# Expert down matrices loaded as four rows a partition, with strided columns in the gate and up products

## The chip, the cores and the metric

The kernel runs on one core of a Trainium2 chip. The metric is the device time of one execution in microseconds (us), taken as the median of several runs. Beside the timed runs there is one profiled execution, from which all rows of the trace below are taken.

## The reference, cut to what matters

A backbone of two layers over 256 latent tokens and 256 context tokens of width 1024. Each layer has three token mixers, whose results are merged and projected, and then a mixture of experts. Only the experts matter here: 16 of them with an inner width of 512, two chosen for each token within its best group of four.

```python
def grouped_moe(h, router_w, router_b, w_gate, w_up, w_down):
    ...                                  # scores, best group, two experts a token
    for e in range(N_EXPERTS):           # 16
        he = jax.nn.silu(h @ w_gate[e]) * (h @ w_up[e])      # (tokens, 512)
        out = out + combine[..., e:e + 1] * (he @ w_down[e]) # (tokens, 1024)
```

`w_gate[e]` and `w_up[e]` are 1024 x 512, `w_down[e]` is 512 x 1024, all fp32, so each matrix is 2 MB and an expert 6 MB. Layer 0 runs the experts over all 512 tokens, layer 1 over the 256 latent ones.

## The kernel before

**Phases.** Each layer runs projections, mixers, branch and gate products, the output projection with the router, and then the experts. The two expert phases lie at about 660 to 931 us and 1347 to 1564 us of the span. The order of all work is written out by hand, engine by engine, and held together by semaphores.

**Capacities.** Experts are ranked by the number of their tokens, and each rank has a fixed capacity (`CAPS`, L49): in layer 0 seven ranks of 96 tokens, one of 128 and eight of 64; in layer 1 eleven of 64 and five of 32. Tokens beyond the capacities go through extra loops, guarded by a condition, that don't run for these inputs. `token_pieces` (L141) cuts a capacity into pieces of 128, 64 or 32 tokens. A piece of width `wid` has `n = 128 / wid` groups side by side on the array: the token rows are the stationary operand, each group gets its own share of the weight columns, and its results land in its own `wid` partitions of PSUM. The 512 hidden features of a piece so become `512 / n` columns over 128 partitions.

**One expert on TensorE** (the loop from L1726): gate(i), from L1738; in some rounds a small product that lists the tokens of a later expert; in layer 1 the sum of the results of i-2 (L1684); the hidden values of i-1 turned (L1646); up(i), from L1754; the token rows of i+1 turned (L1626); in some rounds the slot marks turned (L1671); down(i-1), L1656. Gate and up are both the matmul at L1638. ScalarE takes the silu of the gate result (L2146), VectorE multiplies it with the up result (L2817) and later keeps the turned hidden values (L2807).

**Rows of the contraction.** The gate and up matrices are loaded with eight neighbouring rows of 512 floats in a partition (`(p k)`, L273), 16 KB in one run. The down matrix is loaded in one of two ways. For capacities 64 and 128 (`in_pairs`, L864) a partition gets two pairs of neighbouring rows, runs of 8 KB (`pairs_v`, L276); for 96 and 32 it gets rows p, p + 128, p + 256 and p + 384, runs of 4 KB (`down_v`, L275). The down product needs the hidden features in the same order over partitions as the rows of its matrix. For 64 and 128 VectorE makes it: its multiply writes with a stride of 128 elements (L2814 to L2816). For 96 and 32 no reordering is needed.

**Loads.** SP issues all weight loads of the experts from one queue (L1119 to L1129): behind gate(i) the gate matrix of i + 3, behind up(i) its up matrix, behind down(i-1) the down matrix of i + 1 in layer 0 and i + 2 in layer 1. Each waits for the product that frees its buffer. GpSimd gathers the token rows of the next expert with an indirect DMA (L2969), and ScalarE stores the results of layer 0 except for its last three experts (L2132).

Of the kernel before, what the change touches and what calls it, by code (L numbers as in the profile page):

```python
# [17 lines left out]
ALU = mybir.AluOpType  # L18
# [6 lines left out]
P = 128  # L25
D = 1024
KD = D // P
# [17 lines left out]
KF = FE // P  # L45
# [6 lines left out]
WAYS = ((3, 3, 2), (3, 3, 3))  # L52
# [209 lines left out]
def trunk(nc, x, c, ctx, c_ctx, w_ada, b_ada, norm_mix_g, norm_ffn_g, w_in, diff_lambda, diff_subln_g,  # L262
# [9 lines left out]
    out_v = w_out.rearrange("l (k p) (h c) -> l h p k c", p=P, c=COLS)  # L272
    gate_v = w_exp_gate.rearrange("l e (p k) c -> l e p k c", p=P)  # L273
    up_v = w_exp_up.rearrange("l e (p k) c -> l e p k c", p=P)
    down_v = w_exp_down.rearrange("l e (k p) c -> l e p k c", p=P)  # L275
    pairs_v = w_exp_down.rearrange("l e (h p j) c -> l e p h (j c)", p=P, j=2)  # L276
    list_d = nc.dram_tensor("slot_tokens", (TOK * EXPERTS, 1), I32, kind="Internal").ap()
    h_d = nc.dram_tensor("moe_rows", (TOK, D), F32, kind="Internal").ap()
    y_d = nc.dram_tensor("moe_results", (TOK * EXPERTS, D), F32, kind="Internal").ap()
# [5 lines left out]
    with ExitStack() as stack:  # L285
# [169 lines left out]
        ps = stack.enter_context(nc.psum_tensor("ps", [P, 8, 512], F32))  # L455
# [373 lines left out]
        def expert_slot(s, k):  # L829

            return ring[:, 2 * s * TILE:2 * (s + 1) * TILE].rearrange("p (k c) -> p k c", k=k)
# [29 lines left out]
        def cap_of(l, i):  # L861
            return CAPS[l][RUN[l][i]]

        def in_pairs(cap):  # L864

            return cap in (64, P)

        def on_chip(l, i):

            return EXPERTS - CHIP[l] <= i < EXPERTS  # L870
# [99 lines left out]
        def _(sp):  # L970
# [20 lines left out]
            def expert_tile(l, i, j, e):  # L991

                at = 0
                for part in expert_parts(l, i, j):
                    k = part.shape[1]
                    if j == 2 and in_pairs(cap_of(l, i)):
                        to, of = part.rearrange("p (h j) c -> p h (j c)", j=2), pairs_v[l, e][:, at // 2:(at + k) // 2, :]
                    else:
                        to, of = part, (gate_v, up_v, down_v)[j][l, e][:, at:at + k, :]
                    sp.dma_start(to, of).then_inc(expert_in[i % WAYS[l][j]][j], 16)  # L1000
                    at += k

            def mod_row(l, cond, m, dst, done):
# [19 lines left out]
            for l in range(DEPTH):  # L1023
# [109 lines left out]
                with sp.If(largest > MORE):  # L1133
                    m = more[l]
                    rounds = P * nq[l] // MORE

                    def one_more(s, e, r):
                        k = nth_more(l, s, r)
                        sp.wait_ge(m.go, k)
                        for j in range(2):  # L1140
                            sp.dma_start(expert_slot(j, KD), (gate_v, up_v)[j][l, e]).then_inc(m.weights, 16)
                        sp.dma_start(expert_slot(2, KF).rearrange("p (h j) c -> p h (j c)", j=2), pairs_v[l, e])\
                          .then_inc(m.weights, 16)
                        sp.wait_ge(m.y_kept, k)
                        later = y_d.rearrange("(r q e) d -> r e q d", e=EXPERTS, q=MORE)[r, s]
                        for half in range(2):
                            sp.dma_start(later[:, 512 * half:512 * (half + 1)],
                                         more_y[l][MORE * half:MORE * (half + 1), :]).then_inc(m.y, 16)

                    for s in range(EXPERTS):  # L1150
                        e = sp.value_load(order_i[0:1, s:s + 1], min_val=0, max_val=EXPERTS - 1)
                        with sp.Fori(rounds_from(l), rounds) as r:
                            one_more(s, e, r)
                    if CHIP[l] == EXPERTS:
                        mod_row(l, 1, 5, g2_row[:, 1, :], g2_in)
# [13 lines left out]
        def _(pe):  # L1169
# [45 lines left out]
            for l in range(DEPTH):  # L1215
# [406 lines left out]
                def turn_rows(wid, cap, at=0):  # L1622
# [4 lines left out]
                                            rows_e[at:at + cap, P * j:P * (j + 1)], ident[at:at + cap, at:at + cap])  # L1627
                    return last

                def gate_or_up(to, w, pieces, second=None):  # L1630
                    bank, first_col = to[l]
                    for at, wid, n, col in pieces:
                        cols, col = FE // n, first_col + col
                        for j in range(KD):
                            if second is not None and at == 0 and j == KD // 2:
                                pe.wait_ge(*second)
                            for i in range(n):
                                last = pe.matmul(ps[wid * i:wid * (i + 1), bank, col:col + cols],  # L1638
                                                 rowsT_of[l][:, j, at:at + wid],
                                                 w[j][:, cols * i:cols * (i + 1)], start=(j == 0), stop=(j == KD - 1))  # L1640
                    return last

                def turn_hidden(pieces):
# [537 lines left out]
        def _(dve):  # L2181
# [95 lines left out]
            for l in range(DEPTH):  # L2277
# [532 lines left out]
                def multiply_hidden(cap):  # L2810
                    bank, at = UP_AT[l]
                    cols = FE * cap // P
                    out, a, b = hid_of[l][:, 0:cols], silu_of[l][:, 0:cols], ps[:, bank, at:at + cols]
                    if in_pairs(cap):  # L2814
                        out = out.rearrange("p (h j c) -> p h c j", j=2, c=P)
                        a, b = (v.rearrange("p (h c j) -> p h c j", j=2, c=P) for v in (a, b))  # L2816
                    return dve.tensor_tensor(out, a, b, ALU.mult)  # L2817

                def hidden_of_expert(i):
                    dve.wait_ge(moe.hidT, EXPERTS * l + i + 1)  # L2820
# [290 lines left out]
```

## Time and profile before

| | us |
|---|---|
| median of 3 runs | 1577.15 |
| lowest and highest | 1573.44, 1577.93 |
| the profiled execution, its own time | 1574.45 |
| its span in the trace | 1572.8 |

TensorE is busy for 1494.8 us of the span, VectorE for 697.2, ScalarE for 333.3, GpSimd for 128.3. Busy time is the time in which an engine has an instruction running; PE is TensorE's matmul, PEld its weight load, which overlaps it, DVE is VectorE, ACT ScalarE, POOL GpSimd, and SP the engine that only issues DMAs here. A digit of the forty slices is the busy share of 39.3 us in tenths. Idle time is put down to what released the engine. The matmuls' ends are modelled by the profiler; their starts, and so the pitch from one group to the next, are measured. The DMA share is the mean busy share of the core's 16 DMA engines and can come out a little over 1.

### The profile page before, as it was taken

How to read it: one execution, taken by the hardware profiler on the slowest of the kernel's cores; microseconds unless marked ns; L12 is line 12 of the kernel's file. 1: busy time of each engine (PE TensorE's matmuls, PEld its weight loads, DVE VectorE, ACT ScalarE, POOL GpSimd, SP SyncE). 2: the span in 40 equal slices, each digit the busy share in tenths (PEclk: the TensorE clock that was granted, in tenths of full speed). 3: DMA queues.
4: the chain of work that ended last, by engine and by line, in shares of the span. 5: the costliest groups of instructions: out<-in, count | busy, mean ns of one | idle time of the engine just before them, and what ended most of it. 6: DMA issues, size and time to landing. Idle time of an engine off the chain costs nothing.

```text
span 1572.8 us, 23692 instructions
## 1 busy us (share of the span) xinstructions
PE 1494.8 (95%) x9819; PEld 1015.8 (65%) x9819; DVE 697.2 (44%) x1427; ACT 333.3 (21%) x775; POOL 128.3 (8%) x105
## 2 busy tenths in 40 slices
PE   5999999999999999999999879999999999999985
PEld 2765645766677777865555538776678887655553
DVE  1397777577766342532211135336534312511112
ACT  2121235222222110210111013225322211100011
POOL 0100000033212220100000030000000000000000
PEclk8999999999999999999999999999999999999998
DMA  9575511433534579499999984421134386999997
GB/s 373 188 236 181 161 49 33 141 112 120 184 123 161 185 269 371 156 352 401 394 389 398 396 339 137 143 82 40 41 125 131 120 295 263 364 424 424 417 404 286
DMA packets 127899, 370.09 MB, mean 235 GB/s; under 512 B 14125, under 2 KB 91079, under 8 KB 106796
## 3 DMA queue, kind: packets, MB, share of 16 engines
q1 hardware_dynamic: 118332, 344.86, 59.1%
q10 hardware_dynamic: 5824, 12.96, 2.3%
q0 software_dynamic: 3632, 10.71, 1.9%
q8 instruction: 80, 1.31, 0.3%
q14 instruction: 31, 0.25, 0.1%
HBM read 361.53 MB, written 12.85 MB: 238 GB/s over the span
## 4 chain that ended last, share of the span: by engine, by line
PE 79%; DVE 8%; DMA 7%; issue 3%; ACT 3%; POOL 0%; ACTq 0%; DVEq 0%; POOLq 0%; SPq 0%
PE ps L1638 13%; PE ps L1265 9%; PE ps L1262 9%; PE ps L1435 9%; PE ps L1461 7%; PE ps L1656 7%; PE ps L1568 5%; PE ps L1396 5%; PE ps L1174 3%; DMA arena<-moe_rows,idx_i 2%; DMA ring<-in_w_exp_gate 2%; PE ps L1684 2%; DVE arena L2254 1%; DMA ring<-in_w_ada 1%; PE ps L1300 1%
## 5 line engine op out<-in xcount | busy, mean ns | idle before, releaser
L1262 PE MATMUL ps<-hT,ring 128*128 128x512 f32 (+1 forms) x544 | 207.4, 534 | 0.0
L1265 PE MATMUL ps<-ring,hT 128*128 128x256 f32 (+1 forms) x832 | 173.1, 364 | 3.7 <-DVE arena L2320 2.3
L1265 PEld LDWEIGHTS ps<-ring,hT 128*128 128x128 f32 x832 | 147.0, 190 | 27.5 <-issue 10.3
L1262 PEld LDWEIGHTS ps<-hT,ring 128*128 128x128 f32 x544 | 101.2, 191 | 86.9 <-issue 81.6
L1461 PE MATMUL ps<-arena,ring 128*128 128x512 f32 (+1 forms) x384 | 136.3, 486 | 0.0
L1638 PE MATMUL ps<-arena 128*32 128x128 f32 (+2 forms) x1136 | 95.6, 337 | 2.0 <-DMA arena<-in_w_exp_up 1.3
L1461 PEld LDWEIGHTS ps<-arena,ring 128*128 128x128 f32 x384 | 72.4, 190 | 31.7 <-issue 24.6
L1638 PE MATMUL ps<-ring,arena 128*64 128x256 f32 (+1 forms) x1152 | 89.6, 338 | 3.4 <-DMA ring<-in_w_exp_gate 3.0
L1656 PE MATMUL ps<-arena 128*32 128x256 f32 (+1 forms) x496 | 75.3, 513 | 14.9 <-issue 12.9
L1568 PE MATMUL ps<-ring,arena 128*128 128x256 f32 x384 | 86.2, 380 | 2.5 <-DVE arena L2498 2.5
L1396 PE MATMUL ps<-hT,ring 128*128 128x256 f32 x384 | 87.9, 379 | 0.6 <-ACT arena L1956 0.6
L2807 DVE COPY arena<-ps 128x256 f32<-128x256 f32 (+3 forms) x32 | 14.1, 441 | 160.9 <-PE ps L1646 160.9
L2254 DVE SCALAR_TENSOR_TENSOR arena<-ring,cond,arena 128x2048 f32<-128x2048 f32 x35 | 80.7, 2344 | 1.5 <-DMA ring<-in_w_ada 1.5
L1568 PEld LDWEIGHTS ps<-ring,arena 128*128 128x128 f32 x384 | 71.6, 190 | 14.0 <-DVE arena L2498 3.7
L1638 PEld LDWEIGHTS ps<-arena 128*32 128x32 f32 (+2 forms) x1136 | 58.8, 125 | 33.9 <-issue 15.3
L1638 PEld LDWEIGHTS ps<-ring,arena 128*64 128x64 f32 (+1 forms) x1152 | 59.2, 127 | 32.9 <-issue 11.5
L1396 PEld LDWEIGHTS ps<-hT,ring 128*128 128x128 f32 x384 | 72.3, 190 | 10.3 <-issue 0.8
L1924 ACT ACTIVATE arena<-ps,st 128x512 f32<-128x512 f32 (+1 forms) x96 | 58.2, 612 | 55.8 <-DVE st L2383 39.4
L1435 PE MATMUL ps<-hT,ring 128*128 128x256 f32 x288 | 66.8, 379 | 0.2 <-DVE arena L2320 0.2
L1435 PEld LDWEIGHTS ps<-hT,ring 128*128 128x128 f32 x288 | 54.0, 190 | 16.0 <-issue 9.7
L1174 PEld LDWEIGHTS ps<-arena 128*128 128x128 f32 x448 | 55.9, 192 | 7.8 <-issue 5.6
L1656 PEld LDWEIGHTS ps<-arena 128*32 128x32 f32 (+1 forms) x496 | 25.9, 128 | 54.0 <-issue 47.6
(325 smaller groups left out, 1921.1 us busy)
## 6 DMA issues: line engine op xcount, KB each, us to landing
ring<-in_w_in SPq DMA_DIRECT2D x54, 1024.0 KB, 6.1
ring<-in_w_ada SPq DMA_DIRECT2D x48, 1024.0 KB, 5.1
arena<-in_w_exp_down SPq DMA_DIRECT2D x18, 2048.0 KB, 17.5
arena<-in_w_exp_up SPq DMA_DIRECT2D x15, 2048.0 KB, 17.0
ring<-in_w_exp_down SPq DMA_DIRECT2D x14, 2048.0 KB, 17.9
ring<-in_w_exp_gate SPq DMA_DIRECT2D x12, 2048.0 KB, 17.8
ring<-in_w_exp_up SPq DMA_DIRECT2D x12, 2048.0 KB, 17.1
hT<-in_w_exp_gate SPq DMA_DIRECT2D x10, 2048.0 KB, 17.7
```

Of the source, the lines that this page charges most:

```text
L1174: last = pe.matmul(dst, a, b, start=(i == 0), stop=(i == len(pairs) - 1))
L1262: last = pe.matmul(ps[:, bank, 0:tok.stop - tok.start], w[:, k, at:at + width], hT[:, k, tok], start=(k == 0), stop=(k == KD - 1))
L1265: last = pe.matmul(ps[:, bank, 0:width], hT[:, k, P * tok:P * (tok + 1)], w[:, k, at:at + width], start=(k == 0), stop=(k == KD - 1))
L1396: last = pe.matmul(ps[:, 0, lo:TOK], kview(n)[:, k, P * (m % 2):P * (m % 2 + 1)], hT[:, k, lo:TOK], start=(k == 0), stop=(k == KD - 1))
L1435: last = pe.matmul(ps[:, bank, 0:HALF], weights[:, k, :], rows[:, k, :], start=(fresh and k == 0), stop=(k == 3), skip_group_check=not fresh)
L1461: last = pe.matmul(ps[:, 7 if second else 1 if l else B_BANK, lo:TOK], wide(n)[:, k, P * (m % 2):P * (m % 2 + 1)], oT[BRANCH_ORDER[b_n]][: ...
L1568: last = pe.matmul(ps[:, bank, COLS * quarter:COLS * (quarter + 1)], yT[l][k][:, P * t:P * (t + 1)], w[:, k, :], start=(k == 0), stop=(k = ...
L1638: last = pe.matmul(ps[wid * i:wid * (i + 1), bank, col:col + cols], rowsT_of[l][:, j, at:at + wid], w[j][:, cols * i:cols * (i + 1)], star ...
L1656: last = pe.matmul(ps[wid * i:wid * (i + 1), Y_AT[l] + p + half, 0:cols], hidT_of[l][:, block, wid * side:wid * (side + 1)], w[j][:, cols ...
L1684: return pe.matmul(ps[:, SUM_BANKS[l][t][cols * part // 512], at:at + cols], marksT_of[l][0][r, t, :], y_of(l, i)[r, 0:cols], start=(i == ...
L1924: ins = act.activation(prob[:, g % 2, 512 * j:512 * j + nk], ps[:, 2 + j, 0:nk], ACT.Exp, bias=s[:, 2 + j:3 + j], scale=SCALE, accum_out=s ...
L2254: ins = dve.scalar_tensor_tensor(out=acc, in0=slot(n), scalar=cond[:, k, cnd:cnd + 1], in1=acc, op0=ALU.mult, op1=ALU.add)
```

## The change

All down matrices are loaded with four neighbouring rows in a partition, one run of 16 KB, whatever the capacity. Row 4p + k of the matrix is then in partition p, block k. To bring the hidden features into that order, the gate and up products choose their weight columns with a stride: group i of n takes the columns whose index modulo 4 is one of `4 / n` values, and each block of 128 result columns holds the features k, k + 4, k + 8, and so on. VectorE's multiply reads and writes in straight order for all capacities. The two layouts and the test between them go away, also in the loops that don't run.

```diff
--- before.py
+++ after.py
@@ -272,8 +272,7 @@
     out_v = w_out.rearrange("l (k p) (h c) -> l h p k c", p=P, c=COLS)
     gate_v = w_exp_gate.rearrange("l e (p k) c -> l e p k c", p=P)
     up_v = w_exp_up.rearrange("l e (p k) c -> l e p k c", p=P)
-    down_v = w_exp_down.rearrange("l e (k p) c -> l e p k c", p=P)
-    pairs_v = w_exp_down.rearrange("l e (h p j) c -> l e p h (j c)", p=P, j=2)
+    down_v = w_exp_down.rearrange("l e (p k) c -> l e p k c", p=P)
     list_d = nc.dram_tensor("slot_tokens", (TOK * EXPERTS, 1), I32, kind="Internal").ap()
     h_d = nc.dram_tensor("moe_rows", (TOK, D), F32, kind="Internal").ap()
     y_d = nc.dram_tensor("moe_results", (TOK * EXPERTS, D), F32, kind="Internal").ap()
@@ -861,10 +860,6 @@
         def cap_of(l, i):
             return CAPS[l][RUN[l][i]]
 
-        def in_pairs(cap):
-
-            return cap in (64, P)
-
         def on_chip(l, i):
 
             return EXPERTS - CHIP[l] <= i < EXPERTS
@@ -993,11 +988,7 @@
                 at = 0
                 for part in expert_parts(l, i, j):
                     k = part.shape[1]
-                    if j == 2 and in_pairs(cap_of(l, i)):
-                        to, of = part.rearrange("p (h j) c -> p h (j c)", j=2), pairs_v[l, e][:, at // 2:(at + k) // 2, :]
-                    else:
-                        to, of = part, (gate_v, up_v, down_v)[j][l, e][:, at:at + k, :]
-                    sp.dma_start(to, of).then_inc(expert_in[i % WAYS[l][j]][j], 16)
+                    sp.dma_start(part, (gate_v, up_v, down_v)[j][l, e][:, at:at + k, :]).then_inc(expert_in[i % WAYS[l][j]][j], 16)
                     at += k
 
             def mod_row(l, cond, m, dst, done):
@@ -1137,10 +1128,8 @@
                     def one_more(s, e, r):
                         k = nth_more(l, s, r)
                         sp.wait_ge(m.go, k)
-                        for j in range(2):
-                            sp.dma_start(expert_slot(j, KD), (gate_v, up_v)[j][l, e]).then_inc(m.weights, 16)
-                        sp.dma_start(expert_slot(2, KF).rearrange("p (h j) c -> p h (j c)", j=2), pairs_v[l, e])\
-                          .then_inc(m.weights, 16)
+                        for j in range(3):
+                            sp.dma_start(expert_slot(j, KF if j == 2 else KD), (gate_v, up_v, down_v)[j][l, e]).then_inc(m.weights, 16)
                         sp.wait_ge(m.y_kept, k)
                         later = y_d.rearrange("(r q e) d -> r e q d", e=EXPERTS, q=MORE)[r, s]
                         for half in range(2):
@@ -1627,6 +1616,11 @@
                                             rows_e[at:at + cap, P * j:P * (j + 1)], ident[at:at + cap, at:at + cap])
                     return last
 
+                def of_features(block, n, i):
+
+                    each = KF // n
+                    return block.rearrange("p (c k) -> p k c", k=KF)[:, each * i:each * (i + 1), :]
+
                 def gate_or_up(to, w, pieces, second=None):
                     bank, first_col = to[l]
                     for at, wid, n, col in pieces:
@@ -1637,7 +1631,7 @@
                             for i in range(n):
                                 last = pe.matmul(ps[wid * i:wid * (i + 1), bank, col:col + cols],
                                                  rowsT_of[l][:, j, at:at + wid],
-                                                 w[j][:, cols * i:cols * (i + 1)], start=(j == 0), stop=(j == KD - 1))
+                                                 of_features(w[j], n, i), start=(j == 0), stop=(j == KD - 1))
                     return last
 
                 def turn_hidden(pieces):
@@ -2810,11 +2804,7 @@
                 def multiply_hidden(cap):
                     bank, at = UP_AT[l]
                     cols = FE * cap // P
-                    out, a, b = hid_of[l][:, 0:cols], silu_of[l][:, 0:cols], ps[:, bank, at:at + cols]
-                    if in_pairs(cap):
-                        out = out.rearrange("p (h j c) -> p h c j", j=2, c=P)
-                        a, b = (v.rearrange("p (h c j) -> p h c j", j=2, c=P) for v in (a, b))
-                    return dve.tensor_tensor(out, a, b, ALU.mult)
+                    return dve.tensor_tensor(hid_of[l][:, 0:cols], silu_of[l][:, 0:cols], ps[:, bank, at:at + cols], ALU.mult)
 
                 def hidden_of_expert(i):
                     dve.wait_ge(moe.hidT, EXPERTS * l + i + 1)
```

## Rows read from the trace of the kernel before

**Rows 1.** The page: busy time by engine; DMA in forty slices.

```profile
PE 1494.8 (95%) x9819; PEld 1015.8 (65%) x9819; DVE 697.2 (44%) x1427; ACT 333.3 (21%) x775; POOL 128.3 (8%) x105
...
DMA  9575511433534579499999984421134386999997
```

**Rows 2.** Windows: us; busy (instructions) by engine; granted clock; DMA share; GB/s.

```profile
673.50:875.10 201.60, 199.19 (x2266) 117.97 (x2265) 47.68 (x151) 20.65 (x40) 12.60 (x13) 1.00 1.01 387
875.10:931.10 56.00, 44.76 (x318) 23.44 (x319) 8.01 (x19) 8.83 (x14) 13.79 (x14) 0.91 1.01 404
1347.40:1512.00 164.60, 163.36 (x1337) 88.84 (x1336) 37.10 (x107) 16.40 (x38) 7.21 (x7) 1.00 0.99 407
1512.00:1564.00 52.00, 38.39 (x733) 25.47 (x729) 7.38 (x26) 5.35 (x13) 0.95 (x1) 0.93 0.89 364
```

**Rows 3.** TensorE's timeline: start, length, engine, line, shapes, count [idle before].

```profile
699.21 5.52 PE L1656 MATMUL ps<-ring,arena 128*64 128x512 f32 x48
...
878.46 7.21 PE L1656 MATMUL ps<-arena 128*64 128x512 f32 x48 [3.36 <-issue]
...
911.60 6.25 PE L1656 MATMUL ps<-arena 128*64 128x512 f32 x16 [4.85 <-issue]
...
1524.35 1.93 PE L1656 MATMUL ps<-ring,arena 128*32 128x256 f32 x32
...
1554.07 2.97 PE L1656 MATMUL ps<-arena 128*32 128x256 f32 x32 [2.56 <-issue]
```

**Rows 4.** TensorE's timeline, products for 96, 128, 64, 64 and 32 tokens.

```profile
673.51 5.56 PE L1638 MATMUL ps<-ring,arena 128*64 128x256 f32 x96
...
736.62 7.13 PE L1638 MATMUL ps<-arena 128*128 128x512 f32 x16
...
1413.83 3.62 PE L1638 MATMUL ps<-hT,arena 128*64 128x256 f32 x32
...
1427.89 3.62 PE L1638 MATMUL ps<-ring,arena 128*64 128x256 f32 x32
...
1508.57 1.95 PE L1638 MATMUL ps<-ring,arena 128*32 128x128 f32 x64
```

**Rows 5.** A window over both expert phases, the instructions of L1638 alone.

```profile
660.00:1573.00 913.00, 251.37 (x3232) 164.28 (x3232) 0.99 0.73 278
```

**Rows 6.** VectorE by line and shape: count | busy us, mean ns | idle.

```profile
L2817 DVE TENSOR_TENSOR arena<-arena,ps 128x256 f32<-128x256 f32 x19 | 11.6, 609 | 51.7 <-PE ps L1638 51.7
...
L2461 DVE TENSOR_REDUCE ssc<-arena 128x4 f32<-128x512 f32 x6 | 4.1, 686 | 0.2
...
L2831 DVE TENSOR_TENSOR arena<-ps,arena 128x256 f32<-128x256 f32 x5 | 2.1, 424 | 15.5 <-PE ps L1656 15.5
...
L2608 DVE TENSOR_REDUCE gain<-gain 128x16 f32<-128x128 f32 x3 | 1.1, 367 | 0.1
...
L2677 DVE TENSOR_REDUCE rt_a<-gain 128x32 f32<-128x128 f32 x1 | 0.3, 286 | 0.0
```

**Rows 7.** Groups by line and shape, GpSimd.

```profile
L3038 POOL TENSOR_TENSOR arena<-arena,ret_tab 128x1024 f32<-128x1024 f32 x4 | 9.5, 2371 | 471.0 <-DVE ss_most L2557 410.2 <-DVE arena L2571 60.8
...
L3007 POOL TENSOR_TENSOR hT<-hT 128x1024 f32<-128x1024 f32 x1 | 2.3, 2349 | 262.0 <-PE ps L1265 262.0
```

**Rows 8.** DMA queue of SP, 1396:1400, then 1464:1468 us: packets, MB, share.

```profile
q1 hardware_dynamic: 141, 1.73, 102.6%
...
q1 hardware_dynamic: 121, 1.73, 101.6%
```

**Rows 9.** Windows of 20 us, one in each layer, columns as before.

```profile
720.00:740.00 20.00, 20.00 (x171) 10.31 (x168) 5.07 (x17) 2.18 (x4) 0.97 (x1) 1.00 1.02 404
1400.00:1420.00 20.00, 20.00 (x148) 10.46 (x146) 3.44 (x8) 1.64 (x4) 0.00 (x0) 1.00 1.02 425
```

**Rows 10.** The chain of waits, end of layer 0's experts: start, length, what.

```profile
917.87 12.22 DMA arena<-in_w_exp_down
```

## The prediction

> **What bounds the kernel now.** First the page's head: TensorE is busy for 95% of the span, and the DMA digits stand at 9 over two stretches of some length, slices 17 to 24 and 33 to 39 [rows 1]. These hold the two expert phases, and they alone have what the change touches. Second, windows cut at the phases: in all four of them DMA is at 0.89 to 1.01 of its sixteen engines, and in the two long ones TensorE is idle for 2.4 of 201.6 us and 1.2 of 164.6 us; in the two tails it is idle for 11.2 of 56 us and 13.6 of 52 us [rows 2]. So TensorE's own work sets the pace of both phases for most of their length, and weights that arrive late set it at the end. Third, TensorE's timeline in the tails: gaps of up to 5 us ahead of a down or a gate product, and after them the granted clock is lower (0.91 and 0.93 over the tails [rows 2]): four groups run slow, the first of them 48 down instructions in 7.21 us where 5.52 is usual, the last 32 in 2.97 us where 1.93 is [rows 3]; together some 6 us. Idle time sums to 28.5 us; I take 3 of it as short waits for VectorE and ScalarE (an estimate from the long windows, where most of 3.6 us is of that kind or a wait for gathered rows) and 25.5 as DMA's. What DMA costs TensorE is then 31.5 us.
>
> **TensorE's gate and up products, as they are.** L1638 is both. Each call stands in the trace as two instructions. I count column-times: instructions x columns / groups side by side, since two 64-wide or four 32-wide groups stream at once. A 64-wide piece is 32 x 256 / 2 = 4,096 column-times, 3.62 us; a 128-wide one 16 x 512 = 8,192 in 7.13 us; a 32-wide one 64 x 128 / 4 = 2,048 in 1.95 us; a matrix for 96 tokens is a 64 and a 32 piece, 6,144 in 5.56 us [rows 4]. Layer 0 has seven experts of 96, one of 128 and eight of 64, layer 1 eleven of 64 and five of 32, each with two matrices: 14 x 6,144 + 2 x 8,192 + 16 x 4,096 = 167,936 and 22 x 4,096 + 10 x 2,048 = 110,592, in all 278,528 column-times. L1638 alone is busy for 251.4 us [rows 5], or 0.903 ns a column-time, in keeping with the 0.87 to 0.95 of the single rows.
>
> **The strided columns.** The new right operand takes columns k, k + 4, k + 8, ...: each element lies 16 bytes behind the one before it, where now neighbours follow each other. It holds for all gate and up products, whatever their width. Number and size of the instructions, the stationary operand and the PSUM addresses stay. No TensorE row of before has a strided right operand, so the price is bounded. From below it is nothing; a gain is excluded, as the same columns are streamed. From above, the nearest rows are those of another engine that steps through SBUF. VectorE reduces 128 neighbouring elements in 286 ns (L2677) and 512 in 686 (L2461), 1.04 ns each; L2608 reduces 128 elements that lie 64 bytes apart in 367 ns, 81 more, so 0.63 ns more or 1.67 ns each. Its strided writes agree: L2817 in pairs takes 609 ns for 256 elements against 424 (L2831), 1.76 ns each [rows 6]. GpSimd shows no price: L3038, whose writes lie 512 bytes apart, takes 2,371 ns for 1,024 elements against 2,349 for the straight L3007 [rows 7], but it needs 2.3 ns an element anyway. Read together: an element whose neighbour isn't wanted next costs some 1.7 ns, which shows only on an engine that is faster than that, and TensorE at 0.903 ns is the fastest of the three. I take 1.67 ns, from the one row that reads SBUF with a stride and writes without one.
> The sum: 278,528 x 1.67 ns = 465 us against 251, plus 214 us of TensorE. A 64-token expert of layer 1 then takes some 20 us in place of 14.1 (1413.83 to 1427.89 [rows 4]) for the same 6.3 MB, so the weights are ahead everywhere and the 31.5 us go. Net plus 182. The other ends: VectorE's excess of 0.63 ns laid on 0.903 gives 1.53 ns and plus 175 - 31.5 = 144 us; the write row's 1.76 gives plus 239 - 31.5 = 207 us; no price gives the first rival.
> The Trainium skill has a rule that bears on this, in "Advanced Engine Details and Errata", section SBUF Cachelines: lines are 16 bytes, two hits on one are needed to absorb the SRAM's latency, and a different line at each access is penalized. A stride of four fp32 is a new line every time. The VectorE rows agree, the GpSimd row doesn't show it, and no row here tests it on TensorE; by the rule the change is slower, and if TensorE is exempt the first rival holds.
>
> **The down loads.** Each stays 2 MB at the same place of SP's queue; a partition's part becomes one run of 16 KB in place of two of 8 KB (128 and 64 tokens) or four of 4 KB (96 and 32). Runs of 8 and 16 KB move alike: 1.73 MB in 4 us at 102.6% in a window of gate and up loads, 1.73 MB at 101.6% in one of down loads [rows 8]. For 4 KB take the whole difference between a stretch of layer 0 (404 GB/s) and one of layer 1 (425), both at 1.02 [rows 9], though it also holds layer 0's stores: seven loads, 14.7 MB, 34.5 us for 36.3, so 1.8 us at most, and 1.3 us for the five of layer 1. They count one for one only while the last loads are late, as the last down load of layer 0 is now, which holds the chain for 12.22 us [rows 10]. With slow products they are worth nothing.
>
> **VectorE's multiply.** 19 x (609 - 424) plus some 0.4 us for the 128-token one [rows 6] is 3.9 us of VectorE. It runs behind up(i), and TensorE turns its result only after rows(i+1), down(i-1) and gate(i+1), over 7 us later [rows 3, 4]. At nothing; without that cover 3.9 us. The change adds no wait, semaphore or DMA, and the loops for overflowing experts don't run.
>
> **The forecast.** 1574.45 us (the profiled execution; its span is 1572.8) + 182.5 = 1757; the median of before lies 2.7 us above that execution, so 1760 for a median.
>
> **The rivals.**
> First, on the other side: TensorE reads fp32 slowly enough for the stride to cost nothing. For it: four groups draw four streams side by side at nearly the pace of one (the 32-wide row), so SBUF gives TensorE far more than 4 bytes a column-time. Against it: VectorE at 1.04 ns an element is slower than a TensorE column and still pays. Then the loads alone are left, minus 0 to 3.1 us, and up to 1 us of lowered clock: 1573 to 1577 for a median, 1575 in the middle. It decides from about 0.1 ns a column downwards, where the added 28 us still fit into the 31.5 us of waits. Faster by more than 0.3% needs more from the loads than that bound.
> Second, the groups share one way into the SBUF, so that the price goes with their number: the 128-wide product keeps its time, a 64-wide one takes double, a 32-wide one four times. There are 14 + 16 + 22 = 52 pieces of 64 and 24 of 32: plus 0.903 x (52 x 4,096 + 3 x 24 x 2,048) ns = 325 us, net 294, so 1871. For it: the 32-wide piece is already the dearest per column-time (0.95 ns against 0.87). Against it: that surplus is small.
> Third, a small price, 0.1 to 0.4 ns a column: plus 28 to 111 us less what the waits absorb, 1580 to 1660. No row points to such a size.
>
> **The numbers.** Chances: 1.5 to 1.8 ns a column 0.46; a price by groups 0.11; a small price 0.06; no price 0.37, of which I give 0.21 to within 0.3% (4.7 us, about what a measurement of this kernel can tell from no change) and 0.16 to faster by more, as the bound on the loads is drawn from few windows. So faster 0.16, same 0.21, slower 0.63. The likeliest case's own range is 1715 to 1800. The range for 8 in 10 has to reach the case without a price: 1569 to 1810 leaves out the price by groups and the far end of faster.
>
> **What would show it.** The pitch of the 32 instructions of a 64-wide piece: near 6.8 us in place of 3.62 if right, unchanged without a price; 7.2 us with the 128-wide piece still at 7.1 and the 32-wide at 7.8 if priced by groups. L1638 at 465 us in place of 251, TensorE's gaps in the tails gone, DMA well below 1 in the long windows, L2817's 128x256 form at 424 ns, and every stretch outside the expert phases as before. The forecast is wrong if TensorE streams strided fp32 columns at its present pace.

## The result, and the profile after

The changed kernel takes 1801.37 us (median of 4 runs, 1800.92 to 1802.25) against 1575.52 us for the kernel before beside it. The ratio is 1.1427, with a 95% interval from 1.1407 to 1.1447: 14.3% slower. Its profiled execution has a span of 1800.6 us, 227.8 more than before.

The page's head, as in [rows 1]: TensorE's busy time, and the DMA row of the forty slices.

```profile
PE 1746.6 (97%) x9819; PEld 1041.9 (58%) x9819; DVE 692.3 (38%) x1427; ACT 333.2 (19%) x775; POOL 128.0 (7%) x105
...
DMA  9574214353456945757777664411144776777793
```

TensorE gains 252 us of busy time with the same 9,819 matmul instructions, and the DMA digits of the expert phases (slices of 45 us, the 15th to the 24th and the 34th to the 40th) have fallen from 9 to mostly 4 to 7. One still stands at 9, the 39th, where the experts of 32 tokens begin; TensorE has no wait for a DMA there either, as shown below. Its windows are cut at the phases, with the columns of [rows 2] (us; busy time and instructions of TensorE, its weight loads, VectorE, ScalarE and GpSimd; granted clock; DMA share; GB/s). Below them are the stretches outside the phases and a window of 4 us near the end.

```profile
673.20:1025.00 351.80, 351.15 (x2380) 139.56 (x2381) 48.08 (x157) 22.45 (x43) 13.57 (x14) 1.00 0.70 258
1025.00:1073.40 48.40, 46.99 (x222) 16.35 (x218) 5.87 (x12) 7.35 (x11) 12.92 (x13) 1.00 0.71 249
1485.00:1722.50 237.50, 236.26 (x1118) 89.75 (x1117) 32.87 (x102) 15.47 (x35) 6.23 (x6) 0.98 0.75 287
1722.50:1791.70 69.20, 67.79 (x969) 38.40 (x967) 10.57 (x35) 6.65 (x17) 1.95 (x2) 1.00 0.68 267
...
0.00:660.00 660.00, 630.05 (x2947) 430.31 (x2948) 400.97 (x672) 167.15 (x408) 90.91 (x69) 0.99 0.51 176
1069.00:1485.00 416.00, 406.52 (x2099) 317.69 (x2100) 178.37 (x408) 110.58 (x253) 2.37 (x1) 1.00 0.41 139
...
1779.00:1783.00 4.00, 4.00 (x66) 2.43 (x66) 0.29 (x1) 0.00 (x0) 0.00 (x0) 1.00 0.02 4
```

The same stretches outside the phases in the kernel before:

```profile
0.00:660.00 660.00, 629.83 (x2944) 429.94 (x2945) 401.83 (x670) 167.16 (x408) 91.40 (x69) 0.99 0.51 176
931.00:1347.00 416.00, 407.25 (x2115) 318.62 (x2115) 178.29 (x410) 110.96 (x254) 2.37 (x1) 1.00 0.43 146
```

Outside the expert phases TensorE's busy time is 630.1 and 406.5 us against 629.8 and 407.3, so the loss lies inside the phases. There TensorE is now idle for 0.7 and 1.4 us in layer 0 and 1.2 and 1.4 us in layer 1; the tails of before had 11.2 and 13.6 [rows 2]. DMA has gone from 0.89 to 1.01 down to 0.68 to 0.75. The last row matters later: from 1779 to 1783 us the DMA engines are nearly silent.

TensorE's timeline, the gate or up products that answer to [rows 4] (start, length, engine, line, shapes, count): 96 tokens, 128, 64 twice, 32 twice. L1638 of before is L1632 here.

```profile
673.16 11.25 PE L1632 MATMUL ps<-ring,arena 128*64 128x256 f32 x96
...
777.52 14.65 PE L1632 MATMUL ps<-arena 128*128 128x512 f32 x16
...
1528.42 7.42 PE L1632 MATMUL ps<-hT,arena 128*64 128x256 f32 x32
...
1549.89 7.41 PE L1632 MATMUL ps<-ring,arena 128*64 128x256 f32 x32
...
1737.13 3.87 PE L1632 MATMUL ps<-ring,arena 128*32 128x128 f32 x64
...
1779.15 3.87 PE L1632 MATMUL ps<-ring,arena 128*32 128x128 f32 x64
```

96 instructions take 11.25 us for 5.56, 16 of the widest 14.65 for 7.13, a 64-wide piece 7.42 for 3.62, a 32-wide one 3.87 for 1.95. All of them double, whether one, two or four groups stream side by side. The expert of 64 tokens has a pitch of 21.5 us (1528.42 to 1549.89) where it had 14.1. L1632 alone, as in [rows 5]:

```profile
640.00:1801.00 1161.00, 508.04 (x3232) 190.62 (x3232) 0.99 0.60 220
```

508.0 us over 278,528 column-times is 1.824 ns each, against 0.903. That is 256.7 us more.

The waits of TensorE's matmuls in the two phases (for whom, us in total, times, longest), the largest ones of the expert loops:

```profile
PE ps L1650 <- DVE arena L2801: 1.4, 1, 1.4
...
PE ps L1678 <- DVE arena L2821: 1.0, 2, 0.6
PE ps L1632 <- ACT arena L2088: 0.7, 1, 0.7
```

No wait of TensorE for a DMA is left in either phase; these are short waits for VectorE and ScalarE. VectorE's multiply, as in [rows 6]:

```profile
L2807 DVE TENSOR_TENSOR arena<-arena,ps 128x256 f32<-128x256 f32 x19 | 8.0, 421 | 129.7 <-PE ps L1632 129.7
```

421 ns in place of 609, as forecast, and of no use to the time.

### The profile page after: what moved, and what is told of

Same layout as the page of the kernel before. It is cut to its first block and busy times, and to the rows that moved or that the text cites. A ratio compares the mean times of both kernels' runs of the same rounds, so it can differ in the third digit from the quotient of the medians.

```text
span 1800.6 us, 23692 instructions
## 1 busy us (share of the span) xinstructions
PE 1746.6 (97%) x9819; PEld 1041.9 (58%) x9819; DVE 692.3 (38%) x1427; ACT 333.2 (19%) x775; POOL 128.0 (7%) x105
## 5 line engine op out<-in xcount | busy, mean ns | idle before, releaser
L1632 PE MATMUL ps<-arena 128*32 128x128 f32 (+2 forms) x1136 | 193.1, 538 | 0.7 <-DVE arena L2656 0.6
L1632 PE MATMUL ps<-ring,arena 128*64 128x256 f32 (+1 forms) x1152 | 179.5, 533 | 0.5 <-ACT arena L2140 0.5
L1251 PEld LDWEIGHTS ps<-hT,ring 128*128 128x128 f32 x544 | 101.2, 191 | 86.8 <-issue 81.6
L1632 PEld LDWEIGHTS ps<-arena 128*32 128x32 f32 (+2 forms) x1136 | 67.5, 141 | 110.7 <-issue 100.4
L1632 PEld LDWEIGHTS ps<-ring,arena 128*64 128x64 f32 (+1 forms) x1152 | 68.8, 142 | 101.4 <-issue 90.6
L2801 DVE COPY arena<-ps 128x256 f32<-128x256 f32 (+3 forms) x32 | 14.1, 440 | 271.2 <-PE ps L1640 271.2
L2807 DVE TENSOR_TENSOR arena<-arena,ps 128x256 f32<-128x256 f32 (+3 forms) x32 | 14.0, 438 | 229.8 <-PE ps L1632 229.8
L1385 PE MATMUL ps<-hT,ring 128*128 128x256 f32 x384 | 87.9, 379 | 0.6 <-ACT arena L1950 0.6
L1632 PE MATMUL ps<-hT,arena 128*32 128x128 f32 (+1 forms) x576 | 78.5, 507 | 0.0
L1385 PEld LDWEIGHTS ps<-hT,ring 128*128 128x128 f32 x384 | 72.3, 190 | 10.3 <-issue 0.8
L2088 ACT ACTIVATE arena<-ps 128x256 f32<-128x256 f32 (+2 forms) x30 | 14.5, 484 | 291.5 <-PE ps L1615 280.2
L2959 POOL DMA_INDIRECT arena<-moe_rows,idx_i x23 | 22.7, 987 | 637.8 <-PE ps L1615 601.2
```

What stands on the lines that cost most here:

```text
L1251: last = pe.matmul(ps[:, bank, 0:tok.stop - tok.start], w[:, k, at:at + width], hT[:, k, tok], start=(k == 0), stop=(k == KD - 1))
L1385: last = pe.matmul(ps[:, 0, lo:TOK], kview(n)[:, k, P * (m % 2):P * (m % 2 + 1)], hT[:, k, lo:TOK], start=(k == 0), stop=(k == KD - 1))
L2959: pool.indirect_dma_start(out=rows_e[0:cap, :], out_offset=None, in_=h_d, in_offset=bass.IndirectOffsetOnAxis(ap=idx[0:cap, 0:1], axis=0), ...
```

## The experiments

The theory: the strided right operand of the gate and up products is the whole loss, because TensorE has to fetch 16 bytes of SBUF anew for every column. The rivals: the loads or their writes carry part of it; any step but to the neighbour costs the same; the price grows with the distance. In the runs e1 to e5, e7 and e11 hidden features meet the wrong rows of the down matrix, and in e5 some features are worked out several times and others not at all; the number and the size of the instructions and loads are otherwise those of before. Each ratio is against the kernel before, run on the same chip.

**e1: the strided columns alone**

```diff
+                def of_features(block, n, i):
+                    each = KF // n
+                    return block.rearrange("p (c k) -> p k c", k=KF)[:, each * i:each * (i + 1), :]
-                                                 w[j][:, cols * i:cols * (i + 1)], start=(j == 0), ...
+                                                 of_features(w[j], n, i), start=(j == 0), ...
```

> The kernel before with the strided columns alone: every gate and up product takes columns k, k + 4, ..., while the down loads and VectorE's multiply stay as they were, so the hidden features meet the wrong rows of the down matrix. Theory (the stride on TensorE is the whole loss): 1799 to 1803 us, a 64-wide piece at 7.42 us as in the changed kernel. Rival (the loads in runs of 16 KB, or their writes beside TensorE's reads, carry a part of it): clearly under 1795 us, and the piece shorter than 7.42 us.

1802.28 us, ratio 1.1439 (1.1421 to 1.1456), the changed kernel's own time within the scatter. The window of its gate and up products alone, then one 64-wide piece in its timeline:

```profile
640.00:1810.00 1170.00, 508.04 (x3232) 190.04 (x3232) 0.99 0.60 219
```

```profile
1529.26 7.42 PE L1643 MATMUL ps<-hT,arena 128*64 128x256 f32 x32
```

508.04 us and 7.42 us, both the same as in the changed kernel. The stride on TensorE is the whole loss, as far as the intervals tell (some 3 us to each side); whatever larger runs in the loads and the straight multiply give back once it is there is less than that.

**e2: the down loads alone**

```diff
-    down_v = w_exp_down.rearrange("l e (k p) c -> l e p k c", p=P)
+    down_v = w_exp_down.rearrange("l e (p k) c -> l e p k c", p=P)
-                    if j == 2 and in_pairs(cap_of(l, i)):
+                    if False:
```

> The kernel before with the down loads alone changed to four rows a partition, runs of 16 KB; columns and multiply stay, so the hidden features meet the wrong rows of the down matrix. Theory: 0 to 3.1 us faster than before, 1572 to 1576 us, with the waits for weights in both tails a little shorter. Rival (runs of 16 KB write into one partition for longer and disturb TensorE's reads): over 1580 us. Rival (larger runs were what the change was right about): faster by over 5 us.

1572.25 us, ratio 0.998 (0.9967 to 0.9993): about 3 us faster, an interval from 1 to 5. The windows of the two tails, cut as in [rows 2]:

```profile
875.10:931.10 56.00, 48.84 (x351) 25.65 (x348) 8.53 (x19) 8.82 (x14) 13.77 (x14) 0.94 1.00 395
...
1512.00:1564.00 52.00, 34.97 (x679) 22.97 (x668) 11.18 (x30) 8.12 (x19) 0.95 (x1) 0.95 0.81 340
```

In layer 0's tail TensorE is busy for 48.8 of 56 us in place of 44.8, so it waits 4 us less. In layer 1's it is busy for less, as it is done sooner in this window (its last product of sums starts at 1557.8 us in place of 1562.4). By the starts of the same products, 2.9 us of that are there at the end of layer 0 (its last down product at 928.18 us in place of 931.04), 2.2 at a gate product ahead of layer 1's tail (1506.33 for 1508.57) and 4.6 at the end; this execution is the fastest of e2's eleven. So runs of 16 KB are worth something, and it is small.

**e3 and e4: a stride of two floats, a stride of eight**

```diff
 e3
+                    halves = block.rearrange("p (c k) -> p k c", k=2)
+                    return halves if n == 1 else halves[:, i, :] if n == 2 else halves[:, i // 2, P * (i % 2):P * (i % 2 + 1)]
 e4
+                    each = 8 // n
+                    return block.rearrange("p (c k) -> p k c", k=8)[:, each * i:each * (i + 1), :]
```

> As the run with strided columns alone, but with a stride of two floats (8 bytes) in place of four, in every gate and up product. Theory (what costs is that an element has its 16 bytes to itself): two of four floats are wanted in turn, the pieces keep 3.62 and 7.1 us, and the time is that of before, 1573 to 1579 us. Rival (anything but neighbours costs): as with a stride of four, about 1800 us. Second rival (the price grows with the distance): half of it, about 1670 us less what the waits absorb.

> As the run with strided columns alone, but with a stride of eight floats (32 bytes), blocks of 64 columns. Theory (one element to its 16 bytes is the worst case, farther apart is no worse): as with a stride of four, 1799 to 1803 us, a 64-wide piece at 7.42 us. Rival (the price grows with the distance): far over, 2000 us or more.

Stride two: 1576.78 us, ratio 1.0003 (0.9991 to 1.0015). Stride eight: 1809.98 us, ratio 1.1493 (1.1474 to 1.1512). Gate and up products alone, first with stride two, then with stride eight, and between them one 64-wide piece with stride two:

```profile
640.00:1810.00 1170.00, 263.72 (x3232) 164.85 (x3232) 0.99 0.57 219
```

```profile
1375.42 3.79 PE L1643 MATMUL ps<-hT,arena 128*64 128x256 f32 x32
```

```profile
640.00:1810.00 1170.00, 515.55 (x3232) 191.12 (x3232) 1.00 0.60 219
```

Two floats apart costs 0.947 ns a column-time, 5% over the straight pace; four costs 1.824 and eight 1.851. The whole step lies between 8 and 16 bytes. Eight adds 1.5% to four and brings the time 7 us over the expected 1799 to 1803; e4 also halves the length of the blocks, and which of the two it is stays open. In e3 the pieces don't keep 3.62 us, as the theory had it, but the time is the expected one. Both rivals of e3 fall, and the one of e4. The 12.4 us that stride two adds to TensorE don't show in the time: they fit into the waits for weights.

**e5: a stride of three floats**

```diff
+                    each = KF // n
+                    return block[:, 0:384].rearrange("p (c k) -> p k c", k=3)[:, 0:each, :] if n > 1 else block
```

> The kernel before with gate and up columns at a stride of three floats (12 bytes) for all experts but the one of 128 tokens, which stays straight. Of four such elements two share 16 bytes and two have theirs alone. Theory (each 16 bytes entered cost two column-times, a second element in them is free): 6 for 4, so 1.5 times the straight pace, a 64-wide piece at 5.4 us, and 262,144 column-times x 0.45 ns = 118 us less some 25 absorbed, 1665 to 1675 us. Rival (a limit between 8 and 16 bytes of stride, nothing below it and double above): either 1577 us or 1780 us.

1670.78 us, ratio 1.0617 (1.0601 to 1.0632), in the expected 1665 to 1675. Gate and up products alone, and one 64-wide piece:

```profile
640.00:1810.00 1170.00, 378.16 (x3232) 177.95 (x3232) 1.00 0.59 218
```

```profile
1508.52 5.60 PE L1643 MATMUL ps<-ring,arena 128*64 128x256 f32 x32
```

Without the 128-token expert's 14.2 us, which is straight here, 364 us over 262,144 column-times are 1.388 ns, 1.54 times the straight pace. Three floats apart, four elements lie in three stretches of 16 bytes. At two column-times for each stretch entered that gives 1.5. A limit on the stride alone would have given 1 or 2. A price in proportion to each step, from 8 bytes up to 16, would give 1.5 too; e8 tells the two apart. (The groups side by side read the same columns here, which they do in no other run; whether that has an effect was not tested by itself.)

**e6: all down matrices in pairs, stride two everywhere**

```diff
-                    if j == 2 and in_pairs(cap_of(l, i)):
+                    if j == 2:
+                    by_pair = block.rearrange("p (h c j) -> p h j c", h=2, j=2)
+                    return by_pair if n == 1 else by_pair[:, i, :, :] if n == 2 else by_pair[:, i // 2, i % 2, :]
-                    if in_pairs(cap):     # VectorE's reordering goes away, as in the change
```

> A version meant to beat both: the down matrices of all experts in pairs of rows, runs of 8 KB, the columns of gate and up with a stride of two floats, the multiply straight for all. Theory (a stride of two costs TensorE 2 to 5%, which the waits for weights absorb, and the loads of the twelve experts with runs of 4 KB get a little shorter): 1572 to 1577 us. Rival (the gain of the loads in runs of 16 KB was from the 64-token experts): no better than the run with stride two, 1577 us.

1576.01 us, ratio 1.0002 (0.9987 to 1.0017). The stride of two costs what it cost in e3:

```profile
640.00:1810.00 1170.00, 263.45 (x3232) 164.29 (x3232) 0.99 0.57 219
```

This is the change with 16 bytes shared by two, and it loses nothing of the 14%; neither does it gain.

**e7: stride four in the tail of layer 1 alone**

```diff
+                    if n < 4 or l == 0:
+                        return block[:, FE // n * i:FE // n * (i + 1)]
+                    return block.rearrange("p (c k) -> p k c", k=KF)[:, i, :]
```

> The kernel before with the stride of four floats in the gate and up products of layer 1's five experts of 32 tokens alone, whose features then meet the wrong rows of the down matrix. TensorE gets 10 x 1.92 = 19 us more, in a stretch where it waits 13.6 us, most of it for weights. Theory (the waits absorb the price where weights are late): 2 to 7 us slower than before, 1577 to 1582 us, and the gaps ahead of gate and down products there gone. Rival (the price adds up and the waits stay): 19 us slower, 1594 us.

1578.39 us, ratio 1.0022 (1.0012 to 1.0033), 3.5 us for 18 us of work. Its timeline at the end, two gate products and the last two sums:

```profile
1539.79 3.87 PE L1644 MATMUL ps<-hT,arena 128*32 128x128 f32 x64
...
1551.81 3.85 PE L1644 MATMUL ps<-ring,arena 128*32 128x128 f32 x64
...
1564.02 1.52 PE L1690 MATMUL ps<-arena 32*128 32x256 f32 x16 [0.36 <-DVE arena L2837]
...
1568.38 1.52 PE L1690 MATMUL ps<-arena 32*128 32x256 f32 x16 [0.62 <-DVE arena L2837]
```

The gate products and the last sum of before:

```profile
1529.15 1.96 PE L1638 MATMUL ps<-hT,arena 128*32 128x128 f32 x64 [2.86 <-DMA hT<-in_w_exp_gate]
...
1544.10 2.93 PE L1638 MATMUL ps<-ring,arena 128*32 128x128 f32 x64 [2.96 <-DMA ring<-in_w_exp_gate]
...
1562.44 1.51 PE L1684 MATMUL ps<-arena 32*128 32x256 f32 x16 [0.62 <-DVE arena L2831]
```

The gate products at 1539.79 and 1551.81 have no idle time ahead of them, where those of before waited 2.86 and 2.96 us for their weights; what is left are the waits of 0.36 and 0.62 us for VectorE. The last sum starts at 1568.38 us in place of 1562.44, but 2.9 us of that is already there ahead of the five experts in this profiled execution (a gate product at 1374.75 us, 1371.88 before). By the timed runs four fifths of the price are absorbed where weights are late, and what lies behind the last load is paid.

**e8: two of four neighbours, the next two 16 bytes on**

```diff
-                    if j == 2 and in_pairs(cap_of(l, i)):
+                    if j == 2 and not in_pairs(cap_of(l, i)):     # down_v as in e2
+                    if wide_pairs:     # experts of 64 and 128 tokens: four rows a partition, runs of 16 KB
+                        return block if n == 1 else block.rearrange("p (c h j) -> p h c j", h=2, j=2)[:, i, :, :]
+                    ...                # 96 and 32: pairs with stride two, as in e6
-                        out = out.rearrange("p (h j c) -> p h c j", j=2, c=P)
+                        out = out.rearrange("p (k c) -> p c k", c=P)
```

> Down matrices of the experts of 64 and 128 tokens as four rows a partition (runs of 16 KB), those of 96 and 32 in pairs (8 KB). Gate and up products for 64 tokens take two neighbouring columns, skip two, and so on, so that 16 bytes are entered once for two elements; 128 tokens take all columns straight; in both VectorE reorders in its multiply. 96 and 32 use a stride of two. Theory (what counts is two elements to 16 bytes, not the distance to the next 16): no loss of TensorE beyond that of stride two, 1571 to 1577 us, a 64-wide piece of a 64-token expert at 3.6 to 3.8 us. Rival (any step of 16 bytes in the pattern costs double): layer 1's eleven experts and layer 0's eight pay 3.7 us a matrix, 38 x 3.7 = 141 us, about 1690 us.

1574.24 us, ratio 0.9996 (0.9988 to 1.0005). Two pieces of 64-token experts:

```profile
1376.10 3.79 PE L1645 MATMUL ps<-hT,arena 128*64 128x256 f32 x32
...
1390.37 3.79 PE L1645 MATMUL ps<-ring,arena 128*64 128x256 f32 x32
```

3.79 us, the same as with stride two. A step to the next 16 bytes at every second element is no dearer than a step within them. The steps here are 4 and 12 bytes in turn. If each step of 12 bytes cost by itself what it costs in e5, 1.388 ns for 0.903, every second element would add 0.49 ns and the piece would take 4.6 us (an estimate); so it is the number of elements in the same 16 bytes that counts, not the length of a step. With this pattern the 64-token experts, 19 of the 32, keep the change's 16 KB loads at 5% on TensorE in place of 102%.

**e9: the stride on the stationary operand**

```diff
-                                            rows_e[at:at + cap, P * j:P * (j + 1)], ident[...])
+                                            rows_e[at:at + cap, :].rearrange("p (q k) -> p k q", k=KD)[:, j, :], ident[...])
-    h_toks[l][:, t0 + t, P * k:P * (k + 1)]                       # L1606 and L1704
+    h_toks[l][:, t0 + t, :].rearrange("p (q k) -> p k q", k=KD)[:, k, :]
                                       # and the writes at L2582 and L3038 in straight order
```

> The kernel before, but the stride is put on the stationary operand: GpSimd and VectorE write the token rows in straight order, and TensorE takes every eighth element (32 bytes apart) as stationary columns when it turns or selects them (L1626, L1605, L1703), 232 loads of token rows and 128 of the first two experts' rows in two instructions each, the moving operands unchanged. First theory (the price lies at the reading of SBUF, for either operand): the loads of 128 columns take about double, the 32 products of the first rows 7 us or so in place of 3.8, the eight turns of an expert 1.3 us in place of 0.7, together near 30 us more of TensorE, 1590 to 1605 us. Rival (only the moving operand streams fast enough to pay): no change of those, and VectorE's two strided writes on the path become straight, 0.7 us each way, 1573 to 1577 us.

1596.97 us, ratio 1.0127 (1.0108 to 1.0146), in the range of the first theory. Its timeline at the first rows, at the gate product behind them, and at one turn of a 64-token expert's rows; then the same instructions before:

```profile
667.30 7.97 PE L1174 MATMUL ps<-arena 128*128 128x96 f32 x32
...
683.12 7.72 PE L1638 MATMUL ps<-ring,arena 128*64 128x256 f32 x96
...
1403.26 1.10 PE L1626 MATMUL ps<-cst,arena 64*128 64x64 f32 x8
```

```profile
666.04 3.81 PE L1174 MATMUL ps<-arena 128*128 128x96 f32 x32 [0.33 <-DVE arena L2693]
...
1409.33 0.71 PE L1626 MATMUL ps<-cst,arena 64*128 64x64 f32 x8
```

Eight turns take 1.10 us for 0.71, the 32 products of the first rows 7.97 for 3.81. The gate product of 96 instructions behind them takes 7.72 us for 5.56, though its operands are straight. The windows of e9, then the one of before, show the granted clock (last columns: clock, DMA share, GB/s):

```profile
660.00:680.00 20.00, 18.38 (x112) 17.63 (x113) 12.09 (x44) 2.28 (x5) 1.09 (x1) 0.76 0.92 360
667.30:670.30 3.00, 3.00 (x13) 3.00 (x13) 2.83 (x8) 0.00 (x0) 0.00 (x0) 1.00 1.02 430
679.00:682.00 3.00, 3.00 (x14) 3.00 (x14) 0.00 (x0) 0.00 (x0) 0.00 (x0) 0.50 0.43 161
1370.00:1390.00 20.00, 19.24 (x111) 14.51 (x109) 2.47 (x8) 0.98 (x2) 0.00 (x0) 0.74 0.61 234
1400.00:1420.00 20.00, 20.00 (x148) 11.19 (x146) 4.12 (x12) 2.13 (x5) 0.35 (x1) 1.00 1.01 426
```

```profile
660.00:680.00 20.00, 18.19 (x223) 15.89 (x223) 17.21 (x61) 2.52 (x4) 1.08 (x1) 1.00 0.99 388
```

The granted clock is 0.76 from 660 to 680 us and 0.74 from 1370 to 1390, and 1.00 in the window of before that holds its first rows. But the first rows don't pay for it: they run at the same pace while the clock is still at 1.00 (13 products in the 3 us from 667.3) and at 0.50 (14 in the 3 us from 679). So their 7.97 us is the price of the strided loads, 130 ns a load. What the lowered clock costs lies in the straight gate and up products behind them, 258.2 us in the whole run for 251.4. TensorE is busy for 32.0 us more: 16.6 in the line of the first rows, 9.9 in the turns, 6.8 in the gate and up products, and a little less elsewhere. The forecast of 30 us had 13 for the first rows, 17 for the turns and no lowered clock; that the terms' errors cancel is luck. The same run shows what a strided write costs the other engines: VectorE's sum at L2582 takes 686 ns straight in place of 1,054 for 512 elements, 0.72 ns an element, as the prediction has it from L2817, and GpSimd's L3038 takes 2,352 ns in place of 2,371, next to nothing.

**e10 and e11: the stride of two only where it buys larger runs; those loads alone**

```diff
 e10
-                    if j == 2 and in_pairs(cap_of(l, i)):
+                    if j == 2:
+                    if straight:       # experts of 64 and 128 tokens
+                        return block[:, FE // n * i:FE // n * (i + 1)]
+                    by_pair = ...      # 96 and 32, as in e6
 e11
-                    if j == 2 and in_pairs(cap_of(l, i)):
+                    if j == 2:
```

> Last version meant to beat both: experts of 64 and 128 tokens exactly as before (straight columns, VectorE reorders, runs of 8 KB); those of 96 and 32 load their down matrices in pairs of rows (8 KB in place of 4) and take gate and up columns with a stride of two floats. TensorE pays the 5% only there, 4 to 5 us, absorbed in part. Theory (the loads with runs of 4 KB are the ones worth something, about 2 to 3 us): 1572 to 1575 us, 0 to 0.2% under before. Rival (the price of the stride and the gain cancel, as they did with a stride of two everywhere): within 1 us of before.

> The kernel before with the down loads of the experts of 96 and 32 tokens in runs of 8 KB in place of 4 KB, columns and multiply as they were, so those experts' hidden features meet the wrong rows. It splits the gain of the run with all down loads in runs of 16 KB (ratio 0.998). Theory (nearly all of it comes from leaving 4 KB): ratio 0.998 to 0.999. Rival (it comes from 8 to 16 KB): ratio 1.000.

e10: 1575.11 us, ratio 1.0 (0.9989 to 1.0011). e11: 1574.43 us, ratio 1.0 (0.9981 to 1.0018). The ratios are those of the rivals, but the intervals reach 0.9989 and 0.9981, so neither theory is refuted. Leaving runs of 4 KB for 8 shows no gain, so e2's 3 us would have to come from 16 KB; the intervals of e2 and e11 overlap, though, and where those 3 us arise stays open. No version whose features meet the right rows beat the kernel before beyond its interval.

## Why the prediction was right or wrong

**What bounds the kernel** held. (Of the slices that it names, only 18 to 23 and 35 to 39 stand at 9 in [rows 1]; the windows of [rows 2], on which the rest is built, are as it says.) DMA falls from full to 0.7 when TensorE slows down, and e3 and e7 show the waits taking up 12 us and 15 of 18 us of added work.

**The count of column-times** held: 278,528 of them carried the result, with a pace that is the same within 6% for all widths in the changed kernel.

**The price of a strided column** is the term that was mis-sized. I took 1.67 ns from VectorE's strided reduce; it is 1.824 ns. That is 508 us of gate and up products in place of 465, 43 us more, nearly all of the miss. The end I put above it, 1.76 ns from VectorE's strided write, was too low as well. The choice carried over an absolute time from one engine to another. For TensorE the account that fits all five steps, from neighbours to eight floats, and e8's pairs is its own pace: two column-times for each 16 bytes entered, and no less than one a column. The 5% at two elements to 16 bytes it leaves unexplained. VectorE's 1.67 is 1.6 times its 1.04, so neither its time nor its factor carries over exactly; its rows were right on whether there is a price, and 9% off on its size.

**The waits that go** were 31.5 us by the forecast. The sum closes with 28.9: 256.7 us more of L1632, 227.8 us more of span. Some 2.6 us too many were counted as absorbed.

Together: forecast plus 182.5, then 42.7 for the price and 2.6 for the waits, is 227.8 us. The median of 1801 us lies inside the stated 1569 to 1810 and just above the likeliest case's own 1715 to 1800. The dearest of the prediction's own sums, with 1.76 ns, comes to 1784 for a median, so it is the margin above that sum, and no term of it, that takes 1801 into the range; that part is luck.

**The loads** were bounded at 0 to 3.1 us; e2 has them at about 3, the upper end, and e1 shows nothing of them beside the slow products, within its interval. The reasoning by run length was not confirmed: the bound put all of its gain on the experts with runs of 4 KB, and e11 shows none there, with an interval that reaches 3 us.

**VectorE's multiply** at nothing held: 609 to 421 ns, with no trace of it in the time of e6, which has it too.

**The rivals.** No price on TensorE: refuted by e1, though its other half, that small prices are absorbed, is what e3 shows. A price by groups: refuted by the widths, 128 doubles as 32 does, where it would have kept 7.13 us and made 32 cost 7.8. A small price: not for a stride of four; a stride of two has 0.044 ns a column, less than that rival's 0.1 to 0.4.

**The rule of the Trainium skill** ("Advanced Engine Details and Errata", SBUF Cachelines: 16 bytes, two hits on one for full performance) was right for TensorE: none of the rows before could test it there, and e3, e5 and e8 do. At two hits the price is 5%, at 4 elements in 3 lines 54%, at one hit 102%. GpSimd's L3038 had been the row against it; it writes, at 2.3 ns an element, and e9 has the same writes straight at nearly the same time.

**The writes of the DMA** beside the reads have no part in it either: at 1779 us, with DMA at 0.02, a 32-wide matrix takes 3.87 us as it does at 1737 us.

## What to carry to other kernels

If an order has to be changed on the way from one product to the next, count how many wanted elements share each 16 bytes of SBUF on TensorE's side: in these products fp32 with a stride of two, or pairs of neighbours with the next pair in the next 16 bytes, costs 5%; a stride of four or eight doubles the product. Pairs farther apart, and pairs that cross from one 16 bytes to the next, were not tested. A reordering in VectorE that is off the path, as the write at L2817 was, is free by comparison, even if the instruction takes 609 ns for 421. And where TensorE and DMA are both full, a small price on one of them disappears and a large one shows almost whole: estimate the slack first, then the price.

## What the runs showed of the hardware that I had not expected

- The doubling doesn't depend on how many groups stream: 1.79 ns a column with one (14.65 us for 8,192), 1.81 with two, 1.89 with four (3.87 us for 2,048).
- The stationary operand pays as well for elements 32 bytes apart: 0.39 us for eight turns, which are eight loads in the trace, so 49 ns a load, and 130 ns a load in the first rows (7.97 us for 3.81, 32 loads). Why the two differ was not tested.
- In e9 the granted clock went from 1.00, 2.4 GHz, to 0.50, 1.2 GHz, while TensorE ran the products with strided stationary loads; 13 or 14 of them ended in 3 us at either level. The straight gate product behind them took 7.72 us for 5.56. Before, with straight loads, 27 ended in 3 us (666.1 to 669.1), and the clock stayed at 1.00. What brought it down was not tested by itself.
